# Another order of rotations and query lifts ahead of two attention stages

### What does this kernel compute?

```python
def _rope_2(x, tables):
    cos, sin = tables
    half = x.shape[-1] // 2
    x1, x2 = x[..., :half], x[..., half:]
    return jnp.concatenate([x1 * c - x2 * s, x2 * c + x1 * s], axis=-1)   # c, s: cos and sin, broadcast

# in _project
q = (_rms(q_a, g_mla_q) @ w_mla_qb).reshape(B, T, 4, 64 + 32)
q_nope, q_pe = q[..., :64], _rope_2(q[..., 64:], rope_small)
k_pe = _rope_2(kv_a[..., 128:][:, :, None, :], rope_small)
kv = (_rms(c_kv, g_mla_kv) @ w_mla_kvb).reshape(B, T, 4, 64 + 64)
q_d, k_d = _rope_2(dq, rope_small), _rope_2(dk, rope_small)               # 8 heads of 32
q_g = _rope_2(_rms(gq, g_gqa_q), rope_large)                              # 8 heads of 64
k_g = _rope_2(_rms(gk, g_gqa_k), rope_large)                              # 2 heads of 64

def _sdpa(q, k, v, scale):
    p = jax.nn.softmax(jnp.einsum('bhgqd,bhkd->bhgqk', q, k) * scale, axis=-1)
    return jnp.einsum('bhgqk,bhkd->bhgqd', p, v)
```

### Which lines change?

The five GQA rotations come ahead of the four of the MLA queries in the list. TensorE rotates two tiles after each head's query lifts and the four MLA queries between the key lifts; before, it rotated the MLA queries in a row after all query lifts and the GQA tiles between and after the key lifts. VectorE's memset for the first head stands one rotation earlier, and its low parts stand ahead of the last rotation's sine product.

```diff
         rope2 += [full("small", b[:, t, 0:SEQ]) for b in (diff_q, diff_k) for t in range(2)]
+        rope2 += [full("large", gqa_q[:, t, 0:SEQ]) for t in range(4)] + [full("large", gqa_k[:, 0:SEQ])]
         rope2 += [(b, 64, 32, "rot32", trig[:, 2, :], trig[:, 3, :])
                   for b in [mla_q[:, t, 0:SEQ] for t in range(4)]]
-        rope2 += [full("large", gqa_q[:, t, 0:SEQ]) for t in range(4)] + [full("large", gqa_k[:, 0:SEQ])]
-        OF_QUERIES = range(5, 9)
+        OF_QUERIES = range(10, 14)
...
                 for g in queries[hd]:
                     lift(g)
                 rotate(1 + hd)
-            for j in OF_QUERIES:
-                rotate(j)
+                rotate(5 + hd)
+            rotate(9)
             for hd in range(MLA_H):
                 for g in keys[hd]:
                     lift(g)
-                rotate(9 + hd)
-            rotate(13)
+                rotate(OF_QUERIES[hd])
             for g in values:
                 lift(g)
...
                 if j >= 1:
                     add(j - 1)
-                if j == 11:
+                if j == 10:
                     nc.vector.memset(operand(1)[96:97, :].bitcast(F32), 1.0).then_inc(*fused.on("ones", l, 0))
+                if j == 12:
                     for name, low, raw, high in (
...
```

### What did one profiled run look like?

How to read it: one execution, slowest core, us unless ns; L and a number is a source line. 1 busy time by engine, 2 the same in 40 slices (tenths; PEclk the granted TensorE clock), 3 DMA queues, 4 the chain that set the end, 5 groups by cost and what they waited for, 6 DMA issues and landing times.

```text
span 3499.8 us, 33256 instructions
## 1 busy us (share of the span) xinstructions
PE 3262.0 (93%) x12218; PEld 2077.1 (59%) x12218; DVE 1395.9 (40%) x1983; ACT 916.1 (26%) x1591; POOL 734.7 (21%) x444
## 2 busy tenths in 40 slices
PE   7999989997999999799899989999989999889997
PEld 6554454443444444455555768888864655558886
DVE  3567765353000000407678461111142567641113
ACT  4220130201101010203456332222131246532322
POOL 3120020000000000101235412323210033434442
PEclk9999999998999999899999999999999999989999
DMA  4125605151898888310111111112102101112221
GB/s 186 48 96 220 233 17 199 65 185 76 289 328 321 325 322 315 112 59 25 28 36 38 61 37 60 60 60 72 60 37 80 37 22 43 51 60 96 96 89 56
DMA packets 68407, 402.13 MB, mean 115 GB/s; under 512 B 8736, under 2 KB 10144, under 8 KB 26320
## 3 DMA queue, kind: packets, MB, share of 16 engines
q1 hardware_dynamic: 58752, 364.16, 29.5%
q0 software_dynamic: 9552, 36.64, 2.7%
HBM read 369.04 MB, written 16.25 MB: 110 GB/s over the span
## 4 chain that ended last, share of the span: by engine, by line
PE 79%; DVE 9%; DMA 4%; issue 4%; ACT 2%; POOL 1%; DVEq 0%; SPq 0%; ACTq 0%; POOLq 0%
PE ps L663 11%; PE ps L1700 9%; PE ps L1702 9%; PE ps L1701 9%; PE ps L781 8%; PE ps L2303 7%; PE ps L1232 6%; DMA ring<-in_stream 4%; DVE work L485 3%; PE ps L2318 3%; PE ps L1218 3%; PE ps L1197 2%; PE ps L692 1%; PE ps L2206 1%; PE ps L1736 1%
## 5 line engine op out<-in xcount | busy, mean ns | idle before, releaser
L1701 PE MATMUL ps<-arena_round 128*128 128x512 f32 (+1 forms) x1584 | 541.3, 354 | 0.0
L2146 POOL TENSOR_TENSOR arena_round<-ring,arena_round 128x1024 fp32r<-128x1024 f32 x148 | 355.5, 2404 | 716.3 <-ACT arena_round L1954 716.0
L1700 PE MATMUL ps<-h_round,arena_round 128*128 128x512 f32 (+1 forms) x1056 | 378.8, 359 | 13.1 <-DVE arena_round L597 12.9
L2303 PE MATMUL ps<-ring,arena 128*128 128x512 f32 x736 | 332.3, 600 | 11.6 <-DMA ring<-in_stream 9.0
L1702 PE MATMUL ps<-h_round,arena_round 128*128 128x512 f32 (+1 forms) x1056 | 335.8, 360 | 0.0
L663 PE MATMUL ps<-h,ring 128*128 128x512 f32 (+1 forms) x928 | 331.0, 519 | 4.4 <-DVE mods L828 3.3
L1701 PEld LDWEIGHTS ps<-arena_round 128*128 128x128 f32 x1584 | 298.7, 189 | 44.2
L1232 PE MATMUL ps<-work,arena 128*128 128x512 f32 (+1 forms) x560 | 272.7, 574 | 14.1 <-ACT work L1285 13.9
L663 PEld LDWEIGHTS ps<-h,ring 128*128 128x128 f32 x928 | 176.1, 190 | 159.8 <-issue 151.7
L1700 PE MATMUL ps<-arena_round 128*128 128x512 f32 x720 | 258.9, 360 | 8.5 <-DVE h_round L1869 4.5
L1218 PE MATMUL ps<-arena_round 128*128 128x512 f32 (+2 forms) x504 | 247.0, 563 | 6.3 <-ACT arena_round L1260 6.3
(11 more groups left out here) (322 smaller groups left out, 4458.4 us busy)
## 6 DMA issues: line engine op xcount, KB each, us to landing
ring<-in_stream SPq DMA_DIRECT2D x324, 1024.0 KB, 4.9
y_rows<-arena POOLq DMA_DIRECT2D x23, 512.0 KB, 8.0
arena<-arena SPq DMA_DIRECT2D x72, 96.0 KB, 2.2
arena<-arena SPq DMA_DIRECT2D x24, 192.0 KB, 3.0
x<-in_xT SPq DMA_DIRECT2D x4, 512.0 KB, 5.9
h_rows<-arena POOLq DMA_DIRECT2D x4, 512.0 KB, 3.7
arena<-in_trig POOLq DMA_DIRECT2D x2, 1024.0 KB, 5.6
arena<-arena SPq DMA_DIRECT2D x16, 128.0 KB, 2.4
```

Source lines behind the costliest of these rows:

```text
L1700: pe.matmul(ps[:, banks[pi], 0:cn], wh, high[:, c0:c0 + cn], start=start, stop=False)
L1701: pe.matmul(ps[:, banks[pi], 0:cn], wh, low[:, c0:c0 + cn], start=False, stop=False)
L2146: nc.gpsimd.tensor_tensor(w_low[:, s, :], ring[:, c % RING, a:a + HALF * P], w_high[:, s, :].bitcast(F32), ALU.subtract).then_inc(low_spli ...
L2303: mm = pe.matmul(ps[:, bank, :], unit_h[:, k, :], w, start=(k == 0), stop=(k == KT - 1))
```

### How fast was the old version?

| | |
|---|---|
| median of three runs | 3509.98 us |
| profiled execution, time / span | 3501.65 us / 3499.8 us |
| busy share: TensorE, VectorE, ScalarE, GpSimd | 93%, 40%, 26%, 21% |
| chain that ended last: TensorE, VectorE | 79%, 9% |
| sine product on VectorE (L1650), x28 | 19.2 us, mean 687 ns |
| cosine product on VectorE (L1654), x8 | 8.5 us, from 0.67 us each |
| addition on VectorE (L1664), x28 | 25.1 us, mean 902 ns; 0.68 us, or 1.25 us beside GpSimd |
| memset and two low parts of the first head (L1672, L1678) | 0.70 us and 1.87 us |
| chain, first layer: query lifts of one head / one rotation | 2.58 us / 0.86 us |
| chain, second layer: query lifts of one head / one rotation | 1.72 us / 0.86 us |
| chain, second layer: key lifts of one head and a rotation | 1.43 us + 1.06 us |

### Did it help?

About level: a run takes 0.39% more time than it did.

| | before | after |
|---|---|---|
| median of nine runs each | 3506.97 us (3502.17 to 3514.19) | 3521.54 us (3514.29 to 3526.68) |
| ratio after / before, 95% interval | | 1.0039, 1.0028 to 1.0050 |
| profiled span | 3499.8 us | 3519.7 us |
| busy: TensorE, VectorE, ScalarE, GpSimd | 3262.0, 1395.9, 916.1, 734.7 us | 3274.7, 1394.3, 916.5, 736.2 us |

The kernel became slower by 0.39%, 13.7 us of 3507 us (interval 9.8 to 17.5 us). VectorE's work did not grow. The 12.7 us more of busy TensorE are not more instructions (12218 in both), but the same ones taking longer in some stretches. The ratio is estimated over all runs and is not the quotient of the two medians, which differ by 14.6 us.

What follows compares the result with a forecast made beforehand. The prediction took VectorE to bound the end of the lift stage; gains of 3.9 us in the first layer and 3.5 to 4.3 us in the second made 7 to 8 us, giving 3502 us, range 3494 to 3511 us.

Steps and rivals of the forecast that it cites:

- VectorE sets the end of the lift stage: End of both layers' lift stages: TensorE's wait for VectorE's last sine product costs 7.6 us in both layers together.
- The change fills the early stretch, in which VectorE mostly waits: First layer's query lifts: per head, lifts and two rotations take TensorE 4.3 us; VectorE needs 3.2 us, or 3.9 us.
- The first maximum comes 3.9 us earlier in the first layer, 3.5 to 4.3 us in the second: Attention start: first layer's last addition near 1664.9 us, 0.9 us behind ScalarE's last lift; first maximum at about 1667.0 us.
- The strongest way to a slower kernel: Second layer's query lifts: 3.4 us step against 3.9 us additions, 2 us lost per layer; over 0.3% slower given 0.05.
- All of a gain or loss in the stage reaches the end: Behind the first maximum the chain runs on TensorE, so the whole gain, 7 to 8 us or 0.2%, reaches the end.

### Why was the prediction wrong?

The main cause: the changed order makes TensorE issue, right behind a rotation, the one that uses the same PSUM bank, and it issues the rotations in another order than VectorE and GpSimd take them. With TensorE's rotations put into the order of the list and everything else of the change kept, the kernel took 3502.97 us (0.9977 of before), where the change took 3521.54 us (1.0039) and the kernel before 3507 to 3509 us.

- *VectorE sets the end of the lift stage.* Right for the kernel before. With the change TensorE's 3.94 us of waiting ahead of the scores became 0.73 us, and the stretch from the first value lift to the first maximum went from 9.8 to 7.3 us in the second layer, although the value lifts in it ran 1.6 us longer at a lower clock.
- *The change fills the early stretch, in which VectorE mostly waits.* This step failed. It added up the work of two rotations per head, 4.3 us on TensorE in the first layer against 3.2 to 3.9 us on VectorE, and took it that VectorE may start on each when TensorE ends it. In the list, rotations 1 and 5, 2 and 6, 3 and 7, 4 and 8 share a bank, since the bank is the number modulo 4, and these pairs were issued together: the second waits for the first one's sine product. A head's step took 5.35 us instead of 4.3 us in the first layer and 4.48 us instead of 3.44 us in the second. VectorE's program has 2, 3 and 4 ahead of 5, so in the second layer it still idled 2.63 us per head, and the five additions of rotations 5 to 9 came after the query lifts.
- *The first maximum comes 3.9 us earlier in the first layer, 3.5 to 4.3 us in the second.* Counted from the first rotation it came 8.9 and 5.4 us later. The estimate does not agree with itself either: it put the last addition's end at 1664.9 us, 3.5 us ahead of the 1668.4 us in the trace of before, so with the memsets kept the maximum would move by 3.5 us too. With TensorE in the order of the list the first maximum came 2.8 us earlier in each layer (in the first counted from the second rotation), so the aimed-at gain was there but oversized: the last addition ended 1.4 us behind ScalarE's last lift, not the 0.9 us of the estimate.
- *The strongest way to a slower kernel: slowed additions make VectorE fall behind, the copy of the first head's queries waits, ScalarE holds TensorE up; about 3514 us.* The sequence was seen (ScalarE idle 6.4 us, TensorE 3.1 us ahead of the value lifts), and such a slowdown had been given a chance of 0.05. But slowed additions were not what started it: with TensorE in the order of the list they took 1.04 to 1.24 us beside GpSimd in the second layer, and TensorE did not wait ahead of the value lifts. The order started it, and the waits for the bank come on top. Moving the copy of the first head's queries behind the key lifts, with the changed order kept, took most of TensorE's wait ahead of the value lifts away and gained nothing: 3522.34 us, 1.0033 of before.
- *All of a gain or loss in the stage reaches the end.* Not shown to the microsecond. The stages lost 14.3 us in the profiled executions and 13.7 us were measured, but other parts of these executions differ as well (below). With TensorE in the order of the list the median was 5.8 us under that of before (by the ratio 8 us, interval 5 to 11 us); the 2.8 us of both layers add up to 5.7 us.

In the second layer the 5.4 us of loss split so: 3.5 us for neighbours that share a bank and 4.8 us for the work that piles up on VectorE and GpSimd, less the 2.8 us that the plan gains. The two costs come from a kernel in which VectorE and GpSimd take the rotations in TensorE's changed order: it kept the waits for the bank, lost the pile, and took 3508.37 us, the same as before (0.9998).

The speed of an addition depends on GpSimd. It takes 0.67 or 0.68 us when GpSimd is idle, and about 1.15 us during GpSimd's six cosine products, which then take 9.65 / 6 = 1.6 us each instead of 1.26 us; the sine product, which reads one of its operands from PSUM, takes 0.68 or 0.69 us in both cases. The Trainium skill, "SBUF — State Buffer", section "Who interferes with whom", says that a VectorE instruction with two SBUF inputs contends with a GpSimd instruction that reads SBUF, and that one with at most one SBUF input, outside the two-port modes, does not; the trace agrees, by the times just given.

Two parts of the difference are not traced to the order of the rotations. First, of the first layer's 8.9 us, 3.3 us lie at the first rotation and the first query lifts, at a granted clock of 0.51 (before 1.00). All three variants of the changed kernel show this slow start too (6.2 to 6.9 us instead of 3.6 us), also the one that is faster than before, and in the second layer no kernel does. In all five traces the first rotation starts 19.24 or 19.25 us behind the same earlier group of products, since it waits for VectorE; but TensorE's last 80 products ahead of it took 11.45 us at a granted clock of 0.78 in the trace of before and 9.09 to 10.02 us at 0.90 to 1.00 in the others, so that TensorE then idled 0.79 us before and 2.2 to 3.6 us in the others. No instruction ahead of that place differs, and whether the trace of before or the others are the rule stays open. Without the slow start the two stages lost 5.6 + 5.4 = 11.0 us, still inside the measured interval of 9.8 to 17.5 us.

Second, the attention between the two stages took 5.0 us longer with the change. It did so too (5.4 us) where the copy of the first head's queries was moved and the changed order kept, and not in the two variants in which all three engines take the rotations in one order (0.4 us less than before in both). At one place of it the same wait of 1.45 us stands in the traces, but the 20 us around it ran at a granted clock of 1.00 before and of 0.86 with the change (columns as above; before, then after):

```profile
1710.96:1730.96 20.00, 18.26 (x74) 11.49 (x72) 12.38 (x12) 9.22 (x18) 5.15 (x4) 1.00 0.18 40
1724.84:1744.84 20.00, 18.26 (x64) 11.52 (x63) 11.61 (x11) 8.40 (x17) 5.67 (x5) 0.86 0.18 39
```

So the delay of the stage may cost more behind it through the clock; that is not shown. The other parts go both ways: the first stage starts 5.0 us later with the change, but 7.7 us later in the faster variant, and behind the second stage the kernel with the change was 4.5 us quicker than before.

### What carries over to other kernels?

When operations are interleaved anew on one engine, write down beside it the order in which every other engine takes the same items, and which buffer each item uses: with buffers by index modulo n, two neighbours in the issue order must not be n apart in index. Free time of an engine that works in program order is usable only for the item that is next in its own program, so a sum of its free time bounds a gain only if the orders agree. A wait that shows in the trace is not the cause if taking it away only uncovers the next one; the first engine on which work piles up is the place to look.

### What did the runs show of the hardware?

A wait of TensorE can cost more than itself. With the change it idled 3.1 to 3.3 us ahead of the value lifts, and the same twelve products then took 4.33 and 4.54 us at a granted clock of 0.65 and 0.62, where they took 2.75 us at 1.00 before: half of the wait once more. With the rotations in the order of the list they took 2.86 us at 1.00.

The length of the wait alone does not tell it. Before, the four products of the first scores took 0.94 us at a granted clock of 1.00 right behind waits of 3.94 and 3.66 us; with the copy of the first head's queries moved, the same four products took 1.62 us at 0.50 in the second layer, behind a wait of 2.30 us.
